# Linear attention: banks of their own for the logits of the decays, six banks round for the other units

## The diff under test

Which bank a unit writes.

Before, the n-th unit in PE's order took bank n modulo 8. After it, the logits "l" of half 0 always take bank 6 and those of half 1 bank 7, and the other units go round banks 0 to 5 in their order. `before` is computed from the banks, so that PE waits for the readers of the last unit of the same bank. Units, their order, tiles and all other engines' programs stay as they are, except for the bank that they address.

```diff
         order = its["low"] + [u for i in range(-2, NS + 2) for u in its[i] if u[0] != "sc1"]
-        bank = {u: n % 8 for n, u in enumerate(order)}
-        before = {u: order[n - 8] for n, u in enumerate(order) if n >= 8}
-        return its, bank, before, order[-8:]
+        ring = [u for u in order if u[0] != "l"]
+        bank = {u: 6 + u[2] if u[0] == "l" else ring.index(u) % 6 for u in order}
+        before, used = {}, {}
+        for u in order:
+            if bank[u] in used:
+                before[u] = used[bank[u]]
+            used[bank[u]] = u
+        return its, bank, before, list(used.values())
```

## What the kernel has to compute

```python
def gla_project(h, w_in, dec_w1, dec_w2, dec_b, rope):
    q, k, v, g = jnp.split(h @ w_in, ...)          # 4 heads, dk 128, dv 256; q and k rotated
    low = jnp.einsum('bld,zdr->zblr', h, dec_w1)   # z: forward, backward
    logits = jnp.einsum('zblr,zrk->zblk', low, dec_w2) + dec_b[:, None, None, :]
    log_a = jax.nn.log_sigmoid(logits) / GLA_TAU
    ...
def gla_chunked(q, k, v, log_a, s0, strict):       # chunks of tokens, one direction
    b = jnp.cumsum(la, axis=3)
    q_t, k_t = qc * jnp.exp(qb), kc * jnp.exp(-b)
    att = jnp.where(mask, q_t @ k_t^T, 0)
    kv = k_end^T @ vc
    S_n = dec_n * S_{n-1} + kv_n                   # scan over the chunks
    o = att @ vc + q_t @ S_{n-1}
def gla_merge(o, g, norm_g, w_out):
    return (rmsnorm(o) * norm_g * jax.nn.silu(g)) @ w_out
```

## Baseline

| | |
|---|---|
| median of 3 executions | 2760.79 us (2757.42 to 2781.8) |
| the profiled execution | 2758.66 us, span of its slowest core 2757.1 us |
| spans of the 8 cores | 2735.6 to 2757.1 us, granted clock 0.900 to 0.906 |
| busy share | PE 80%, VectorE 64%, ScalarE 56%, GpSimd 43% |

### Profiler output for the unedited kernel

One profiled execution on the slowest core, in us unless ns is written; L12 is line 12 of the kernel. 1 busy time (PEld: TensorE's weight loads), 2 busy tenths in 40 slices (PEclk: granted clock), 3 DMA queues, 4 the chain that ended last, 5 costly groups with the idle time before them and its releaser, 6 DMA issues.

```text
span 2757.1 us, 64389 instructions; the slowest of 8 cores (2735.6 to 2757.1 us)
## 1 busy us (share of the span) xinstructions
PE 2198.9 (80%) x21328; PEld 1564.4 (57%) x21328; DVE 1763.7 (64%) x3886; ACT 1547.4 (56%) x3280; POOL 1184.6 (43%) x945
## 2 busy tenths in 40 slices
PE   3767877878789988997887677887788998888775
PEld 2545665654466666665444465666445666666541
DVE  0445556559577777776693455555695777777667
ACT  0435666656466556665464466657465655556533
POOL 1135555559622222211493365556694222221139
PEclk9988998899999999997799898889899999999777
DMA  9442324155567676644555332322556666565545
GB/s 236 130 108 65 78 55 93 47 100 176 148 114 116 101 117 117 119 78 78 125 181 140 87 63 66 77 62 67 126 176 152 106 87 88 88 87 87 83 111 168
DMA packets 442403, 296.69 MB, mean 108 GB/s; under 512 B 329248, under 2 KB 395104, under 8 KB 442080
## 3 DMA queue, kind: packets, MB, share of 16 engines
q1 hardware_dynamic: 287792, 206.88, 31.7%
q0 software_dynamic: 108704, 37.96, 12.8%
q10 hardware_dynamic: 45584, 47.75, 5.6%
HBM read 219.32 MB, written 36.70 MB: 93 GB/s over the span
## 4 chain that ended last, share of the span: by engine, by line
PE 39%; POOL 17%; issue 14%; DMA 11%; DVE 11%; ACT 7%; DVEq 1%; SPq 0%; ACTq 0%; POOLq 0%
PE psum L701 7%; PE psum L693 7%; POOL arena L1588 7%; PE psum L576 5%; DMA arena<-arena 4%; PE psum L786 4%; POOL arena L1590 3%; PE psum L597 3%; DVE t L1318 3%; PE psum L759 2%; PE psum L772 2%; POOL xt L1450 2%; DVE t L1313 2%; POOL arena L1501 2%; DVE arena L1242 2%
## 5 line engine op out<-in xcount | busy, mean ns | idle before, releaser
L1026 ACT ACTIVATE arena<-t,nm 128x832 bf16<-128x832 f32 (+1 forms) x544 | 513.8, 945 | 373.6 <-DVE nm L1313 194.0
L1543 POOL TENSOR_TENSOR arena<-arena 128x512 bf16<-128x512 f32 (+1 forms) x72 | 86.8, 1205 | 917.6 <-DVE arena L1287 917.6
L1313 DVE CUSTOM_DVE_ANT_0 t<-psum,arena 128x832 f32<-128x832 f32 x416 | 391.5, 975 | 101.3 <-PE psum L759 79.3
L701 PE MATMUL psum<-arena,hT 128*128 128x128 bf16 x4480 | 302.3, 230 | 2.5 <-ACT UT L982 2.3
L701 PEld LDWEIGHTS psum<-arena,hT 128*128 128x128 bf16 x4480 | 278.3, 104 | 18.9 <-issue 12.0
L813 PE MATMUL psum<-arena,UT 128*128 128x512 bf16 x1120 | 265.8, 398 | 19.6 <-DVE t L1356 15.4
L693 PE MATMUL psum<-hT,arena 128*128 128x512 bf16 (+1 forms) x1216 | 277.0, 376 | 2.5 <-ACT UT L982 1.3
L583 PE MATMUL psum<-arena,hT 128*128 128x256 bf16 x2304 | 268.8, 273 | 0.4 <-DVE arena L1165 0.4
L786 PE MATMUL psum<-arena 128*128 128x64 bf16 (+1 forms) x3520 | 222.1, 201 | 43.1 <-DMA arena<-arena 43.1
L583 PEld LDWEIGHTS psum<-arena,hT 128*128 128x128 bf16 x2304 | 225.5, 98 | 27.1 <-issue 0.9
L786 PEld LDWEIGHTS psum<-arena 128*128 128x128 bf16 (+1 forms) x3520 | 176.3, 102 | 75.4 <-issue 46.0
(11 more groups left out here) (137 smaller groups left out, 4210.8 us busy)
## 6 DMA issues: line engine op xcount, KB each, us to landing
adaW<-ada_w ACTq DMA_DIRECT2D x39, 1024.0 KB, 6.1
xs<-arena SPq DMA_DIRECT2D x54, 512.0 KB, 2.9
arena<-natab SPq DMA_DIRECT2D x32, 640.0 KB, 5.4
xt<-xs SPq DMA_DIRECT2D x35, 512.0 KB, 4.7
lnb<-rope SPq DMA_DIRECT2D x32, 512.0 KB, 4.1
xt<-xt SPq DMA_DIRECT2D x128, 128.0 KB, 2.4
arena<-na_w_in POOLq DMA_DIRECT2D x64, 256.0 KB, 5.6
arena<-xin SPq DMA_DIRECT2D x18, 512.0 KB, 7.1
```

The source lines that it names most:

```text
L701: ins = e.matmul(ps_u[:, i * 128:(i + 1) * 128], lhsT=hT[:, k, tk(t)], rhs=Wp[:, wslot(p) + w, k, :], start=k == 0, stop=k == KC - 1)
L1026: e.activation(out=E[:, 2 * hp + (n + 1) % 2, 0:cols], in_=Sx[:, hp, 0:cols], func=AF.Exp, scale=-1.0, bias=nm[:, (n + 1) % T, hp:hp + 1], ...
L1313: e.tensor_tensor_reduce(out=Sx[:, hp, c0:c0 + m], in0=S[hp][:, c0:c0 + m], in1=tab[:, 2 * (p % 2) + hp, tc:tc + m], scale=1.0, scalar=3.0 ...
```

## Measured

New time over old: 1.014, so slower.

| | before | after |
|---|---|---|
| median | 2759.11 us (4 executions, 2756.43 to 2781.8) | 2799.7 us (4 executions, 2790.89 to 2838.68) |
| ratio, with 95% interval | | 1.014 (1.0106 to 1.0173) |
| spans of the 8 cores in the profiled execution | 2735.6 to 2757.1 us, median 2748 | 2762.0 to 2796.7 us, median 2772 |
| granted clock, by core | 0.900 to 0.906 | 0.880 to 0.897 |

The changed kernel is 1.4% slower. In some executions the cores of one half of the chip run at a lower granted clock and take longer, as in the 2838.68 us; every ratio leaves such executions out, and the medians do not. From here on a line of the changed kernel has a number that is 6 higher than the same line before (line 1184 of before, the gate's multiplication, is line 1190 after; line 1178, the logits, is line 1184 after; the scores' line 602 is 608, the sums' line 597 is 603).

The account below looks back on a forecast made before the run. The prediction took PE not to be the bottleneck of the linear-attention iterations, since it waits for VectorE's work in its order. Sum: 2760.8 + 6 + 8 - 7, about 2768 us, range 2742 to 2796.

Parts of the forecast that it names:

- the stalls of the outputs' transposes ("u") on the logits would go, and bring nothing by themselves: Linear-attention layers: PE's 49.0 us of waits at line 644 vanish, but the gain is taken back a few instructions later.
- the scores would wait for the gate instead: Next scores (line 602) fall into the first gate product's bank, which VectorE's line 1184 frees after the same decays.
- the scores, and with them the projections and the cumulative sums, would start 0.1 to 0.3 us later in each iteration, 30 x 0.2 = 6 us: Some 15 iterations with both halves in each of two layers: 6 us of loss.
- the projections behind the short group of tiles would wait for the gate, about 1 us in each of eight places: Where the short group leaves fewer units, q waits for the gate instead of the logits: 8 us more.
- about 7 us would come back: What is gained at transposes that stalled may return half of the 6 and 8 us lost.
- the first head would be the strongest way to a worse time: Five gateless iterations: first projection waits for a state update, 3 us in 4 iterations of 2 layers, 24 us, about 2792.
- the two losses: 6 us from later scores in iterations with both halves, and 8 us from q waiting behind the short group.

## Review

### Why the prediction was too small

The prediction was 2768 us, a loss of 7 us; the changed kernel took 2799.7 us against 2759.11 us, 40 us more. On the median core it was 24 us more, of which 23.6 us lie in the two linear-attention layers.

**The cause.** The change moved a wait of PE from the logits of the decays to the gate, and the gate's bank is free later. The logits' bank is free when VectorE has taken their minimum; the gate product needs three passes of ScalarE, and then a multiplication that VectorE runs after that same minimum. In the changed kernel PE starts the next scores 0.26 us (median) after the end of that multiplication; before, it started them anywhere from 0.5 us ahead of that end to 1.5 us behind it. Adding only PE's waits for the gate to the old kernel gave 2786.97 us, 1.0103 of it (1.0078 to 1.0127), and 20.1 of the 23.6 us by which the two layers grew; adding only the other waits of the shorter ring gave 1.0048 (1.0019 to 1.0078) and 4.9 us. With the gate's product freed early, by one pass of ScalarE instead of three, the change cost nothing that can be seen (0.9993 of the old kernel with it, 0.9998 without).

**That the stalls of the outputs' transposes ("u") on the logits would go, and bring nothing by themselves: right.** Those stalls came to 49.0 us in one layer, all of them are gone, and the layers took longer. PE's wait there had been the visible end of a wait for VectorE, and PE reached the same VectorE program again a few instructions later.

**That the scores would wait for the gate instead: right.** 13 waits, 20.1 us in all, stand in one layer's trace where one of 1.4 us stood before.

**That the scores, and with them the projections and the cumulative sums, would start 0.1 to 0.3 us later in each iteration, 30 x 0.2 = 6 us: the step that failed.** It took the matmuls between the scores and the sums to last as long as before, and gave their length no term. From the end of VectorE's operation on the first half's logits to the first cumulative sum, summed over the 15 iterations from the sixth to the twentieth, in the rows of the timeline (median of 8 cores, us):

| | total | projections, scores, keys | "u", modulation | idle |
|---|---|---|---|---|
| layer 0 before | 97.2 | 69.0 | 21.3 | 7.0 |
| layer 0 after | 104.9 | 71.8 | 6.9 | 25.9 |
| layer 2 before | 97.0 | 70.2 | 21.3 | 5.5 |
| layer 2 after | 106.5 | 74.0 | 7.0 | 25.6 |

That is 7.7 and 9.5 us more, 17 us in 30 iterations: 0.57 us for each on the mean, not 0.2. The loss of an iteration lies in this stretch: from the sums on to the next logits 12 of the 15 iterations in layer 0, and 11 in layer 2, took the same to 0.01 us. Some 6 us of the layers' 23.6 us are not in it: 3 us lie between the sums and the next logits, 2.4 us of them in the nineteenth iterations, and the rest is not placed.

The mean hides two things of opposite sign. Take the eleven iterations of each layer from the seventh to the twentieth that are neither behind the short group with projections nor the step into the last head. Their scores did not start later but earlier after the logits, by 2.2 and 1.7 us in all, since "u" and the modulation's piece had gone out of the way. But from the scores to the sums PE was then busy for 53.0 and 55.3 us where it had been for 48.1 and 49.1 us, with the same matmuls, and on every core of both layers it was longer. The granted clock in these stretches was 0.70 and 0.67 on the mean, and 0.79 and 0.77 before. So the lead was lost, and more, at a lower clock. Together these 22 iterations lost about 6.5 us; that this is near the 6 us forecast for the ordinary iterations is luck, since the scores were 3.9 us earlier and the matmuls 11 us longer. Those 11 us are the term that was put at nothing. Without them, by an estimate from these numbers, the stretch would have grown by about 6 us, as the whole sum of the prediction has it. Most of the rest of the 17 us is in the iterations left out of the eleven, which are told below.

One iteration shows where the low clock falls. On core 7 before, the granted clock was 0.50, the lower level of 1.2 GHz, from 431.9 to 438.7 us: PE had stalled, and "u" (1.01 us), the modulation's piece (0.95 us) and the start of the projection ran in what was left of it. In the changed kernel "u" and the piece ran ahead of it, inside the stall, in 0.61 and 0.58 us; the clock was at its lower level from 439.4 to 446.2 us, and the scores, which start at 441.76 us, and the projection met it: its eight matmuls took 3.62 us instead of 2.64 us, with no wait between them. Windows of core 7, before (the stall, then from "u" to the sums) and after (from the state updates to the scores, then to the sums); the columns are the stretch, its length, busy time and instructions of PE, PE's weight loads, VectorE, ScalarE and GpSimd, the granted clock, the DMA share and GB/s:

```profile
429.40:435.20 5.80, 0.04 (x1) 0.03 (x1) 5.52 (x13) 2.48 (x5) 5.09 (x5) 0.71 0.28 90
435.20:441.60 6.40, 6.40 (x36) 4.10 (x37) 3.25 (x9) 4.06 (x7) 2.36 (x2) 0.73 0.66 84
```

```profile
434.00:441.70 7.70, 1.54 (x16) 1.06 (x13) 6.59 (x14) 4.26 (x8) 5.03 (x5) 0.85 0.36 86
441.70:447.80 6.10, 6.04 (x24) 2.94 (x25) 2.10 (x7) 2.26 (x4) 2.33 (x1) 0.63 0.50 70
```

That the longer matmuls come with the six banks is shown: in the eleven iterations PE was busy from the scores to the sums for 47.9 to 50.8 us in all four kernels with eight banks round (the old one, and that with the gate's waits added, with the other waits added, with the gate in one pass), and for 51.9 to 55.3 us in both with six (the changed one, and that with the gate in one pass). That they come from "u" and the piece having left the stretch ahead of the scores is argued from the iteration above; no kernel moved these two alone. It also means that the added gate waits and the change lose nearly the same time by different ways: with the gate's waits alone the scores of the eleven iterations start 2.6 and 2.3 us later and the matmuls behind them are busy as long as before (48.8 and 47.9 us). That the one accounts for most of the other by its size is in part luck.

**That the projections behind the short group of tiles would wait for the gate, about 1 us in each of eight places: too many places, and too little in each.** Where the iteration behind the short group of two tiles has projections (two in each layer), the way from the logits to the sums grew by 1.99 and 1.13 us in layer 0 and 1.49 and 0.97 us in layer 2; the last iteration that still has sums behind two halves, the step into the last head, grew by 1.76 and 1.75 us, a term that the prediction did not have. There both the gate and the copy of "u" hold PE up: with either wait alone it grew by 1.8 or 1.5 us. These two, 5.6 and 3.5 us, are about half of the 17 us.

**That about 7 us would come back: near in size, by luck.** The 7 us were half of the two losses, with no row behind them. In eight iterations of the two layers the way from the logits to the sums got shorter, by 1.3 us at most and 5.7 us together.

**That the first head would be the strongest way to a worse time: wrong.** Its projections were to wait for a state update and to lose 24 us. By the starts of VectorE's masks the first five steps took 1.0 us more in layer 0 and 2.6 us less in layer 2; the loss sits where both halves run.

**What stays open.** The median core grew by 24 us, the slowest of the profiled executions by 40 us (2757.1 to 2796.7). In the three executions of the changed kernel that the ratio goes by, the slowest core took 15 to 25 us more than the median core, in 17 of the old kernel 5.5 to 16 us, and in nine of the old kernel with the other waits added 7 to 28 us. In the profiled one, cores 2 and 3 of the changed kernel ran layer 0 at a granted clock of 0.81 and 0.82 and took 492.4 and 488.8 us, while the other six ran it at 0.86 to 0.88 in 475.4 to 484.7 us. Two cores of the changed kernel with the short gate had the like in layer 0 (0.77). No core of a profiled kernel with eight banks round had it there, but that need not be the change: the old kernel, too, has an execution in which four cores stand at 0.875 to 0.889 and the other four above 0.90 (2770.34 us). So some 16 of the 40 us have no shown cause: they are the share of the slowest core alone.

### What to carry to other kernels

Before a buffer is set apart for one unit, look at what takes its place in the ring: a wait that is taken away only helps if the next wait of the same engine ends earlier, so read, for each unit behind it, when the reader of its new predecessor ends in that reader's program order. When a unit comes to be released by an instruction, add the time from that instruction's end to the start (0.26 us here on the median, from VectorE's multiplication to the scores), also where the trace of before shows the two side by side. And look at which matmuls stand first behind a stall: if work is moved from there into the stall, what follows may meet the lower clock in its place. Two of eight banks kept for units that the next sums wait for anyway cost 1.4% here; with the late release made early, the same six banks round cost nothing that could be seen (0.9993 against 0.9998). The Trainium skill, page "Perfetto Trace Analysis", section "Matmul Optimizations", asks that all eight PSUM banks be used. Both kernels here use all eight and stand 1.014 apart, so no run here tests that sentence.

### What the runs showed of the hardware

Work that was moved ahead into a stall did not keep TensorE fast for what followed. On core 7, with 1.54 us of matmuls inside 7.70 us, the clock granted in the 6.10 us behind them was 0.63 on the mean, and eight 512-column matmuls took 3.62 us where they had taken 2.64 us. Over eleven iterations of a layer the same matmuls kept PE busy for 53.0 and 55.3 us at a mean granted clock of 0.70 and 0.67, and before for 48.1 and 49.1 us at 0.79 and 0.77.

From the end of a VectorE instruction on PSUM to the start of the scores that it released it took 0.26 us on the median in the changed kernel.

The Trainium skill, page "TensorE: Matmul & The Clock Gate", section "A second HAM failure mode: psum-queue depth-cycling", tells of a kernel in which cycling through PSUM banks makes TensorE pause often, so that its clock goes back and forth between its two levels. The trace agrees that the clock goes back and forth in a kernel that cycles through its banks: on core 7 it fell to the lower level 17 times in layer 0 before, and 16 times after. On the mean it was 0.88 from 204 to 544 us before and 0.85 after, and 0.88 and 0.84 from 1554 to 1895 us. Both kernels cycle, so no run here shows that the cycling is the reason.
